# Banks of the up and dense stages, the bias of the last Ln, and who issues one store

## The edit

Three edits. (1) `up` uses three pairs of banks (2 to 7) in turn, and pair p > 2 waits for the products of pair p - 3; VectorE reads the same banks. (2) In the dense stages with s > 0 the tiles rotate over banks 0, 1, 6 and 7; tiles 2 and 3 have no wait for the residual, tile m > 3 waits for that of tile m - 4. (3) At the end VectorE makes, from the first half's square sum alone, sum / D + eps, ahead of `Yg`; ScalarE's Ln takes the second half's sum as its input and this column as its bias; the store of half 0 is issued by ScalarE behind its own scaling, that of half 1 by SP.

```diff
         def dense_ps(s, m):
-            return bank(O_BANK[m] if s == 0 else m % 2)[:, 0:W - 2 * s]
+            return bank(O_BANK[m] if s == 0 else (0, 1, 6, 7)[m % 4])[:, 0:W - 2 * s]
...
-            for i in range(2):
-                cols = slice(i * HALF, (i + 1) * HALF)
-                sp.wait_ge(final_made[i], 1)
-                sp.dma_start(out[:, cols], Yo[:, cols]).then_inc(stored, 16)
+            sp.wait_ge(final_made[1], 1)
+            sp.dma_start(out[:, HALF:D], Yo[:, HALF:D]).then_inc(stored, 16)
             sp.wait_ge(stored, 32)
...
-                        else:
-                            pe.wait_ge(x_new, KT * s + m - 1)
+                        elif m > 3:
+                            pe.wait_ge(x_new, KT * s + m - 3)
...
-                    if p > 1:
-                        pe.wait_ge(raw_made, (l * FT + p - 1) * 2)
+                    if p > 2:
+                        pe.wait_ge(raw_made, (l * FT + p - 2) * 2)
...
-                    b = 2 + 2 * (p % 2)
+                    b = 2 + 2 * (p % 3)
...
                 act.wait_ge(ss_sum, 1)
-                act.activation(ss[:, 3:4], ss[:, 2:3], ACT.Ln, bias=epsb[:, 0:1], scale=1.0 / D).then_inc(ss_ln, 1)
+                act.wait_ge(ss_made, 2)
+                act.activation(ss[:, 3:4], ss[:, 1:2], ACT.Ln, bias=ss[:, 2:3], scale=1.0 / D).then_inc(ss_ln, 1)
...
                 act.activation(Yo[:, 0:HALF], Yg[:, :], ACT.Copy, scale=ss[:, 3:4]).then_inc(final_made[0], 1)
+                act.wait_ge(final_made[0], 1)
+                act.dma_start(out[:, 0:HALF], Yo[:, 0:HALF]).then_inc(stored, 16)
...
-                        dve.tensor_tensor(raw[p % 2][kind][:, 0:n], bank(2 + 2 * (p % 2) + kind)[:, 0:n],
+                        dve.tensor_tensor(raw[p % 2][kind][:, 0:n], bank(2 + 2 * (p % 3) + kind)[:, 0:n],
                                           Rm[:, own(s)], ALU.mult).then_inc(raw_made, 1)
...
             dve.wait_ge(ss_made, 1)
+            dve.tensor_scalar(ss[:, 2:3], ss[:, 0:1], 1.0 / D, EPS, ALU.mult, ALU.add).then_inc(ss_sum, 1)
             dve.tensor_tensor(Yg[:, :], bank(0), g_row[:, 0:HALF], ALU.mult).then_inc(half_gained, 1)
             dve.wait_ge(ss_made, 2)
-            dve.tensor_tensor(ss[:, 2:3], ss[:, 0:1], ss[:, 1:2], ALU.add).then_inc(ss_sum, 1)
             dve.wait_ge(ss_r, 1)
```

## What the kernel has to compute

```python
def conv_ffn(h, w_up, conv_w, conv_b, w_down):
    u = dwconv3(h @ w_up, conv_w) + conv_b          # 1024 -> 2 x 2816
    gate, val = jnp.split(u, 2, axis=-1)
    return (jax.nn.silu(gate) * val) @ w_down       # 2816 -> 1024

x = x + diff_attention(rms_norm(x, g0), ...)
x = x + conv_ffn(rms_norm(x, g1), ...)
x = x + short_conv_mixer(rms_norm(x, g2), ...)      # (b * dwconv3(c * u, w)) @ w_out
x = x + conv_ffn(rms_norm(x, g3), ...)
return rms_norm(x, final_g)                         # x * rsqrt(mean(x^2) + 1e-5) * g
```

## Where the time went without the edit

| | us |
|---|---|
| median of 3 runs | 620.94 |
| lowest and highest run | 570.73, 662.43 |
| profiled execution | 570.83 |
| its span, slowest core (core 6) | 569.0 |
| spans of the eight cores | 566.5 to 569.0 |
| TensorE busy in the span | 554.3 |
| VectorE, ScalarE, GpSimd busy | 340.7, 208.1, 52.5 |

### Its profile

One profiled execution on the slowest core, in us unless ns is written; L12 is line 12 of the kernel. 1 busy time (PEld: TensorE's weight loads), 2 busy tenths in 40 slices (PEclk: granted clock), 3 DMA queues, 4 the chain that ended last, 5 costly groups with the idle time before them and its releaser, 6 DMA issues.

```text
span 569.0 us, 9607 instructions; the slowest of 8 cores (566.5 to 569.0 us)
## 1 busy us (share of the span) xinstructions
PE 554.3 (97%) x3970; PEld 504.5 (89%) x3970; DVE 340.7 (60%) x614; ACT 208.1 (37%) x359; POOL 52.5 (9%) x65
## 2 busy tenths in 40 slices
PE   8999989999999999999999999999999999999996
PEld 7777967877898778799999999999999999999884
DVE  2678887889889667671455555000433155588893
ACT  3873423333441422243533333001001254454582
POOL 0000000000000000003100000111000300055550
PEclk9999999999999999999999999999999999999999
DMA  7968401121520104059999999999999889644570
GB/s 183 330 187 272 100 0 38 38 74 38 184 66 10 39 0 149 0 143 320 339 342 340 340 337 329 297 338 339 326 342 354 327 275 286 215 149 149 166 241 37
DMA packets 20715, 114.36 MB, mean 201 GB/s; under 512 B 2624, under 2 KB 4288, under 8 KB 11456
## 3 DMA queue, kind: packets, MB, share of 16 engines
q1 hardware_dynamic: 20672, 113.76, 62.2%
HBM read 109.03 MB, written 0.52 MB: 193 GB/s over the span
## 4 chain that ended last, share of the span: by engine, by line
PE 83%; DVE 8%; ACT 5%; DMA 2%; issue 1%; SPq 1%; DVEq 0%; ACTq 0%
PE PS L679 36%; PE PS L443 12%; PE PS L497 11%; PE PS L658 9%; PE PS L548 3%; PE PS L615 3%; PE PS L516 2%; DMA Xr<-x 2%; PE PS L716 2%; PE PS L718 2%; PE PS L717 2%; DVE Xr L1040 1%; DVE Kb L1106 1%; ACT XGh L804 1%; ACT Sc L847 1%
## 5 line engine op out<-in xcount | busy, mean ns | idle before, releaser
L679 PE MATMUL PS<-XG,ring 128*128 128x134 f32 (+2 forms) x1792 | 204.6, 276 | 1.3 <-issue 1.1
L679 PEld LDWEIGHTS PS<-XG,ring 128*128 128x128 f32 x1792 | 203.4, 190 | 1.9 <-issue 1.9
L1214 DVE SCALAR_TENSOR_TENSOR T<-raw,par,T 128x132 f32<-128x132 f32 (+1 forms) x176 | 68.8, 438 | 10.3 <-ACT T L937 7.6
L937 ACT ACTIVATE T<-raw,par 128x132 f32<-128x132 f32 (+1 forms) x88 | 41.8, 492 | 48.1 <-DVE raw L1202 48.1
L1202 DVE TENSOR_TENSOR raw<-PS,Rm 128x134 f32<-128x134 f32 (+1 forms) x88 | 24.5, 291 | 57.7 <-PE PS L679 43.1
L658 PE MATMUL PS<-H,ring 128*128 128x132 f32 (+1 forms) x480 | 54.7, 276 | 0.5 <-DVE XO L1183 0.5
L658 PEld LDWEIGHTS PS<-H,ring 128*128 128x128 f32 x480 | 54.2, 190 | 0.8 <-issue 0.8
L497 PE MATMUL PS<-Wvh,XGh 128*128 128x512 f32 x128 | 52.6, 411 | 0.1
L497 PE MATMUL PS<-Wvh,XGl 128*128 128x512 f32 x128 | 50.1, 391 | 0.0
L497 PE MATMUL PS<-Wvl,XGh 128*128 128x512 f32 x128 | 50.0, 391 | 0.0
L443 PE MATMUL PS<-XGh,Wkh 128*128 128x512 f32 x128 | 43.5, 401 | 1.7 <-ACT Wkh L807 1.5
(11 more groups left out here) (131 smaller groups left out, 731.9 us busy)
## 6 DMA issues: line engine op xcount, KB each, us to landing
ring<-up SPq DMA_DIRECT2D x44, 1024.0 KB, 23.2
ring<-cin SPq DMA_DIRECT2D x8, 1536.0 KB, 37.5
ring<-down SPq DMA_DIRECT2D x8, 1408.0 KB, 28.5
ring<-rows SPq DMA_DIRECT2D x22, 512.0 KB, 4.3
Wvr<-wv SPq DMA_DIRECT2D x4, 1024.0 KB, 12.9
rot<-rot SPq DMA_DIRECT2D x32, 128.0 KB, 2.3
Xr<-x SPq DMA_DIRECT2D x6, 512.0 KB, 12.2
Wkr<-wk SPq DMA_DIRECT2D x6, 512.0 KB, 3.4
```

The costliest lines, as they stand in the source:

```text
L679: ins = pe.matmul(bank(b)[:, 0:W - 2 * s], ring[u % SLOTS][:, c:c + P], XG[:, kt, own(s)], start=kt == 0, stop=kt == KT - 1)
L937: act.activation(T[p % 2][kind][:, 0:n - 2], raw[p % 2][kind][:, 1:n - 1], ACT.Identity, bias=ffn_col(l, p, kind, 3), scale=ffn_col(l, p, ...
L1214: dve.scalar_tensor_tensor(out=t, in0=raw[p % 2][kind][:, off:off + n - 2], scalar=ffn_col(l, p, kind, c), in1=t, op0=ALU.mult, op1=ALU.ad ...
```

## Expected

TensorE, 83% of the chain, was taken as the bound, so only removing its gaps or shortening the tail pays. 0.64 + 0.98 + 0 + 0.20 + 0.05 = 1.87 us off 570.83 gave 569.0, range 567.0 to 572.3.

## On the chip

About level: a run takes 0.4% less time than it did.

| | before | after |
|---|---|---|
| median of 8 runs, us | 571.71 | 569.30 |
| lowest run | 570.73 | 568.91 |
| profiled execution | 570.83 | 569.0 |
| its span, slowest core | 569.0 | 567.2 |

The ratio of the times is 0.996, 95% interval 0.995 to 0.9969, so 1.8 to 2.9 us less. 569.3 lies 0.3 us above the forecast of 569.0 and inside the range. (The 620.94 that stood for the kernel before was the median of three runs, two of them of a disturbed kind; the ratio leaves such runs out.)

What follows compares the result with a forecast made beforehand.

Steps and rivals of the forecast that it cites:

- The two up starts: Start of both up stages: a third pair of banks removes TensorE's gap at pair 2, gaining 0.64 us.
- the two tiles 2: Dense stages s = 1 and s = 2: four banks remove tile 2's wait for tile 0's residual, gaining 0.98 us.
- Pairs 20 and 21: Second up stage: both gaps vanish, 1.59 us, but the lead is lost again in the last stage: worth 0.
- The gate of row 12: Last stage: TensorE waits some 1.6 us for GpSimd's low part of row 12; rival that it does not hold, 0.13.
- The bias: Tail: Ln takes a square sum as bias and starts after ScalarE's own last write, gaining 0.20 us.
- The store: End: ScalarE issues one store 0.41 us earlier, but bytes bound the landing, so it gains 0.05 us.
- The slower rival: End: ScalarE's store, first on its queue, lands late; decides above 1.87 us, 572.3 to 573.7 us; chance 0.10.
- The sum: All terms: 0.64 + 0.98 + 0 + 0.20 + 0.05 = 1.87 us off 570.83, so 569.0 us; chance 0.55.

Runs made afterwards that it cites:

- the parts alone: Kernel before with three pairs of banks in the up stages alone: ratio 0.9985; with four banks in the dense stages alone: ratio 0.998.
- The wait put back: Changed kernel, but pairs p > 2 wait for the products of pair p - 2 again: stretch 291.16 to 291.27 us, ratio 0.9956.
- row 12 moved: Low part of row 12 moved from GpSimd to VectorE: ratio 0.9948 in the changed kernel, 1.0002 in the kernel before.
- both mended: Changed kernel, row 12's low part on VectorE, `ss_made` wait written first on ScalarE, VectorE's `ss_made` wait dropped: ratio 0.9943; with both stores on SP 0.9944.
- three pairs of kernels: Each pair differs only in half 0's store issuer, SP or ScalarE; result to end 3.07 and 3.17, 3.01 and 3.10, 3.08 and 3.17 us.
- the last two kernels: Changed kernel with row 12's low part on VectorE and the doubled waits mended: ratio 0.9943; the same with both stores on SP: 0.9944.
- three kernels: Changed kernel with row 12's low part on VectorE: ratio 0.9948; also with doubled waits mended: 0.9943; also with both stores on SP: 0.9944.

## Review

### Why the prediction came out as it did

**The two up starts and the two tiles 2: right.** 0.64 and 0.98 were forecast, 0.62 and 0.98 measured by the parts alone. Costing a gap by the weight loads (idle time plus the 0.07 us by which they normally overlap) was what made the terms fit; the idle times of the matmuls alone would have given 0.5 for the tiles 2 and nothing for the starts.

**Pairs 20 and 21: right, at 0.** The gate of row 12 took 1.82 - 0.24 = 1.58 us more, against 1.59 of lead. The wait put back and row 12 moved show it from both sides. The Trainium skill (Perfetto Trace Analysis, section Matmul Optimizations) tells to leverage all 8 PSUM banks. The trace agrees that the stalls behind too few banks vanish, 1.45 us here; the time followed only when the next gate was moved too.

**The bias: the size was right, the edit did not give it.** The term was 0.20 us; measured alone it was 0.07 at VectorE's result and 0.13 at the end of the span. The step that failed is that Ln can start 0.02 to 0.03 us after its own engine's last write: that holds only if the wait for this write stands on Ln itself. The edit put two waits in front of Ln (`ss_sum`, then `ss_made`) and left two in front of VectorE's last instruction (`ss_made`, then `ss_r`), since the addition that had carried one of them is gone. In both places the wait written last became an instruction of its own, and it was the one that is met last: `ACTq L965`, `DVEq L1266`, 0.06 to 0.07 us each. With both mended the result comes 0.19 us earlier than before (2.03 against 2.23), and with both stores on SP so does the end (5.11 against 5.30). I read the diff for what each instruction computes and not for how many waits each would have.

**The store: wrong in sign, small.** I gave it a gain of 0.05 us; three pairs of kernels show a loss of some 0.09. I had also read the earlier trace rows wrongly: by the trace it was the first store that landed 2.1 us after its issue and the second that took 2.5, so they landed 0.75 us apart on core 6 and not together. That the issue is not the limit does hold: issued at once, the two land 2.5 to 2.7 us after issue, against 2.0 and 2.2 in turn, and in slices of 0.25 us the transfers ran at about 390 to 430 GB/s either way (core 4 of the last two kernels). Why the end is later by 0.09 was not tried. The rule of the Trainium skill (DMA: Bandwidth & Descriptors, section Issuing engines are not separate DMA queues) is that issuing from several engines saves only the sequencer's time. The trace agrees that no more is saved; here not even that is seen in the end of the span. The slower rival asked for a loss of over 1.87 us, and ScalarE's issue took 0.41 us and its store landed in 2.5. What fills the 3.0 to 3.2 us between VectorE's result and the end of the span, beyond the transfer itself, was not tried.

**The sum.** 1.87 us were forecast; the profiles show 1.64 in the stages and 5.30 - 5.26 = 0.04 behind them, 1.68 together. The stages' terms were right to 0.02, the tail's were too large by 0.21. The difference of the profiled times, 570.83 - 569.0 = 1.83, comes closer to the forecast by luck: core 6, the slowest before, was one of those that end 0.2 us late, and core 3, the slowest after, was not. The ratio gives 2.3 (1.8 to 2.9), a little more than the profiles.

### What to carry to other kernels

A buffer more removes a stall, but the time falls only if no later wait is set by an engine that the stall did not hold up: look along the program for the next place where the stalled engine meets another one's work, and see with how much slack. Where the slack is 0, move that work in the same edit. When an edit takes an instruction away, look where its waits go. Where an instruction has two waits, write the one that is met last first.

### What the runs showed of the hardware that I had not expected

- Of two waits in front of an instruction the one written last became an instruction of its own, on ScalarE and on VectorE. Where it is also the one met last it cost 0.06 to 0.07 us: 0.78 against 0.72 us to Ln, 2.16 against 2.03 to the result with both mended.
- Two stores of 256 KB issued at once from ScalarE and SP land 2.5 to 2.7 us after issue on most cores; issued by SP 0.4 us apart they take 2.0 and 2.2 (2.5 on single cores), and the span ends some 0.09 us earlier.
- The spread between the profiled cores arises mostly ahead of the first up stage (4.8 us). Behind it a stretch of 289.56 us without any wait of TensorE agrees within 0.01 us over eight cores and three kernels.
